# Keys and values of the memory as exact products, the second convolution block by block, and splits six units ahead

## What was changed

- The weights of the keys (4 units) and of the values (4 units) are no longer split. They are read from the ring as float32 and meet the memory in one exact product in place of three. The memory is copied once by ScalarE and has no low part any more.
- The second convolution (`conv_b`) runs one block of 128 channels at a time, eight times, where it ran in four pairs. Six blocks stand at the g2 gates 2 to 7, one after the split for yc 1, one after that for yc 5.
- The taps of the first convolution are skipped at four places and made up at the first g2 gates.
- A unit may be split when it is up to six units ahead of what TensorE has done (it was four), still at most two splits ahead.
- VectorE gets 42 more semaphore increments that nobody waits for in the dense part.

```diff
--- before.py
+++ after.py
@@ -75,6 +75,7 @@
 MEAN_AFTER = 4
 TAIL, HEAD = T, T + NSAMP
 LAST = 3
+TAPS_FIRST = 1
 SCORES = [0, 1, 2, 3, 8, 4, 5, 6, 7, 9]
 BRANCHES = [(2, "yc"), (0, "ya"), (1, "yb")]
 SEG_A = K_A - 1 + DSEQ
@@ -215,11 +216,11 @@
         for n in range(JC):
             p.step([(l, "q", n)], (l, "q", n), split=True)
         for n in range(H_C):
-            p.step([(l, "k", n)], (l, "k", n), split=True)
+            p.step([(l, "k", n)], (l, "k", n))
         for m in range(2):
             p.tile(l, "v", m)
         for c in range(4):
-            p.step([(l, "v", m) for m in range(2)] if c == 3 else [], (l, "v", c), split=True)
+            p.step([(l, "v", m) for m in range(2)] if c == 3 else [], (l, "v", c))
         turns_of = [(p.next_bank + n) % BANKS for n in range(BANKS)]
         for n in range(2):
             p.tile(l, "ss", n, bank=turns_of[n])
@@ -403,11 +404,11 @@
         merged = place("merged", [P, KT, 2 * T], arena_at + 4 * off[0], F32R)
         v = cut(JB * T)
         ua, ig, ig_flat = blocks_of(v, JA, LEN_A), blocks_of(v, JB, T), v
-        v, meml = share(JB * T, ("meml", KT, N_MEM))
+        v = cut(JB * T)
         pT, aa = blocks_of(v, 5, 2 * N_MEM), blocks_of(v, JB, T)
         v, oTh = share(JC * T, ("oTh", JC, T))
-        v, memh, hgh = share(JB * T, ("memh", KT, N_MEM), ("hgh", JB, T))
-        rr = blocks_of(v, JB, T)
+        v, hgh = share(JB * T, ("hgh", JB, T))
+        rr, mem = blocks_of(v, JB, T), blocks_of(v, KT, N_MEM)
         gg_flat = cut(JB * T)
         gg = blocks_of(gg_flat, JB, T)
         sa_flat = cut(JA * T)
@@ -488,7 +489,7 @@
         evac = [sem(f"evac{b}") for b in range(BANKS)]
         x_in, par_in = sem("x_in"), sem("par_in")
         xt_in = [sem("xt_in0"), sem("xt_in1")]
-        memh_ready, meml_ready = sem("memh_ready"), sem("meml_ready")
+        mem_ready = sem("mem_ready")
         xtl_ready, xn_ready, xn_half = sem("xtl_ready"), sem("xn_ready"), sem("xn_half")
         oh_ready = sem("oh_ready")
         sah_ready, sal_ready = sem("sah_ready"), sem("sal_ready")
@@ -596,7 +597,7 @@
         def near(u, step):
 
             return (plan.split[u] < sum(done <= step for done in split_steps) + AHEAD and
-                    u < sum(done <= step for done in plan.unit_done) + 2 * AHEAD)
+                    u < sum(done <= step for done in plan.unit_done) + SLOTS)
 
         def four_samples(v, q):
 
@@ -694,7 +695,7 @@
                 if u - SLOTS in plan.split:
                     sp.wait_ge(lo_done, plan.split[u - SLOTS] + 1)
                 elif u - SLOTS in mem_units:
-                    sp.wait_ge(meml_ready, mem_units.index(u - SLOTS) + 1)
+                    sp.wait_ge(mem_ready, mem_units.index(u - SLOTS) + 1)
                 elif u >= SLOTS:
                     sp.wait_ge(mm_done, plan.unit_done[u - SLOTS])
                 sp.dma_start(ring[:, u % SLOTS, :], stream[plan.stands_at.get(u, u)]).then_inc(slot_full[u % SLOTS], 16)
@@ -951,8 +952,8 @@
 
                         for m, u in enumerate(mem_units[2 * l:2 * l + 2]):
                             slot_wait(act, u)
-                            act.copy(memh[:, 4 * m:4 * m + 4].rearrange("p a b -> p (a b)"), ring[:, u % SLOTS, :])\
-                                .then_inc(memh_ready, 1)
+                            act.copy(mem[:, 4 * m:4 * m + 4].rearrange("p a b -> p (a b)"), ring[:, u % SLOTS, :])\
+                                .then_inc(mem_ready, 1)
                     made(l, "za", 2 * n + 1)
                     frees(act.activation(sg[:, n], bank(l, "za", 2 * n + 1)[:, 0:T], ACT.Sigmoid,
                                          bias=col(l, "b_in", ZA_G + n)), l, "za", 2 * n + 1)
@@ -1037,7 +1038,6 @@
                 split_for(tile_of(l, "yc", KT - 1).done)
 
                 act.wait_ge(spl_ready, 1)
-                act.wait_ge(meml_ready, 2 * (l + 1))
                 for n in range(JB):
                     made(l, "rg", n)
                     frees(act.activation(rr[:, n], bank(l, "rg", n)[:, 0:T], ACT.Sigmoid,
@@ -1326,19 +1326,17 @@
                .then_inc(spl_ready, 1)
 
             for l in range(DEPTH):
-                def conv_b(j0):
-
-                    for j in (j0, j0 + 1):
-                        emptied(dve, l, "zb", j)
+                def conv_b(j):
+
+                    emptied(dve, l, "zb", j)
                     for k in range(K_B):
-                        for j in (j0, j0 + 1):
-                            w = col(l, "w_conv_b", K_B * j + k)
-                            for out, in_ in ((cb[:, j, 0:SEQ], zb[:, j, k:k + SEQ]),
-                                             (samp(cb[:, j, SEQ:T]), seg_b(j, k, DSEQ))):
-                                if k == 0:
-                                    ins = dve.tensor_scalar(out, in_, w, col(l, "b_conv_b", j), ALU.mult, ALU.add)
-                                else:
-                                    ins = mac(out, in_, w, out)
+                        w = col(l, "w_conv_b", K_B * j + k)
+                        for out, in_ in ((cb[:, j, 0:SEQ], zb[:, j, k:k + SEQ]),
+                                         (samp(cb[:, j, SEQ:T]), seg_b(j, k, DSEQ))):
+                            if k == 0:
+                                ins = dve.tensor_scalar(out, in_, w, col(l, "b_conv_b", j), ALU.mult, ALU.add)
+                            else:
+                                ins = mac(out, in_, w, out)
                         if k < K_B - 1:
                             link(ins)
                         else:
@@ -1347,14 +1345,6 @@
 
                 dve.wait_ge(hist_ready, HIST * (l + 1))
                 for j in range(JA):
-                    if j == 3:
-
-                        for n, u in enumerate(mem_units[2 * l:2 * l + 2]):
-                            dve.wait_ge(memh_ready, 2 * l + n + 1)
-                            dve.tensor_tensor(meml[:, 4 * n:4 * n + 4].rearrange("p a b -> p (a b)"),
-                                              ring[:, u % SLOTS, :],
-                                              memh[:, 4 * n:4 * n + 4].rearrange("p a b -> p (a b)").bitcast(F32),
-                                              ALU.subtract).then_inc(meml_ready, 1)
                     split_at(l, "za", 2 * j + 1)
                     filled(dve, l, "za", 2 * j)
                     emptied(dve, l, "za", 2 * j + 1)
@@ -1409,21 +1399,27 @@
                         largest(n)
                     if key == (l, "zg", 5):
                         probabilities()
+                    if key not in ((l, "zb", 4), (l, "zb", 5), (l, "zg", 0), (l, "zg", 5)):
+                        tap(taps.pop(0))
+                for _ in range(TAPS_FIRST):
                     tap(taps.pop(0))
-                for k in taps:
-                    tap(k)
                 def samples_lo(q):
 
                     dve.wait_ge(oh_ready, (H_C + 2) * l + H_C + q + 1)
                     frees(dve.tensor_tensor(four_samples(oTl, q), diagonal(bank(l, "ot", q)),
                                             four_samples(oTh, q).bitcast(F32), ALU.subtract), l, "ot", q)
 
+                blocks_b = list(range(JB))
                 for n in range(KT):
                     split_at(l, "g", 2, n)
-                    if n == 3:
+                    if n == 1:
+                        tap(taps.pop(0))
                         samples_lo(0)
-                    if n in (0, 1, 2, 6):
-                        conv_b({0: 0, 1: 2, 2: 4, 6: 6}[n])
+                    for _ in range((2, 1, 1)[n] if n < 3 else 0):
+                        if taps:
+                            tap(taps.pop(0))
+                    if 2 <= n < KT:
+                        conv_b(blocks_b.pop(0))
                     if n == MEAN_AFTER + 1:
                         filled(dve, l, "mean", 0)
                         dve.wait_ge(conv_a_tap, K_A * (l + 1))
@@ -1452,6 +1449,8 @@
                     dve.wait_ge(lna_sig, JA * l + j + 1)
                     dve.tensor_tensor(sa[:, j], sa[:, j], sg[:, j], ALU.mult).then_inc(lna_done, 1)
                 split_at(l, "yc", 5)
+                conv_b(blocks_b.pop(0))
+                assert not blocks_b and not taps
                 for n in range(KT):
                     split_at(l, "yc", n)
                     filled(dve, l, "yc", n)
@@ -1567,6 +1566,8 @@
                         emptied(dve, l, "u", f)
                         if f:
                             hidden_lo(f - 1)
+                            for _ in range(2):
+                                dve.sem_inc(dve_placed, 1)
                     hidden_lo(FT - 1)
                     split_for(last_rows(l, "down", FT))
                     residual(2 * l + 1, l, "down")
@@ -1843,20 +1844,21 @@
                 for n in range(JC):
                     blocks((l, "q", n), xTh, xTl, T)
 
-                pe.wait_ge(meml_ready, 2 * (l + 1))
+                pe.wait_ge(mem_ready, 2 * (l + 1))
                 for n in range(H_C):
```

(17 more changed lines are left out.)

## The computation

```python
z = x @ w_in + b_in                       # z_a, z_b, z_g, q, z_m
u = z_a[..., :D_A] * sigmoid(z_a[..., D_A:])
y_a = silu(layer_norm(conv31(u))) @ w_a_out
c_b = conv4(z_b)                          # second convolution, 1024 channels
y_b = (rg_lru(c_b) * gelu(z_g)) @ w_b_out
kv = mem_prompt @ w_mem_kv[l]             # keys and values of 256 memory tokens
y_c = softmax(q @ k.T / sqrt(128)) @ v @ w_c_out
merged = g[0] * y_a + g[1] * y_b + g[2] * y_c
return merged @ w_mix_out
```

## Baseline

| what | value |
|---|---|
| median time | 1917.92 us |
| the profiled execution | 1920.39 us, span 1918.6 us, granted clock 0.978 |
| TensorE (PE) busy | 1806.6 us, 94% |
| VectorE (DVE) busy | 1454.7 us, 76% |
| ScalarE (ACT) busy | 1050.2 us, 55% |
| low parts, L589 on VectorE | 234 of 1224 ns, 285.3 us |
| high parts, L583 on ScalarE | 234 of 1046 ns, 243.5 us |
| first convolution, 256 columns, L1192 on VectorE | 576 of 383 ns, 180.0 us |

### Profiler output for the unedited kernel

One profiled execution on the slowest core, in us unless ns is written; L12 is line 12 of the kernel. 1 busy time (PEld: TensorE's weight loads), 2 busy tenths in 40 slices (PEclk: granted clock), 3 DMA queues, 4 the chain that ended last, 5 costly groups with the idle time before them and its releaser, 6 DMA issues.

```text
span 1918.6 us, 30252 instructions
## 1 busy us (share of the span) xinstructions
PE 1806.6 (94%) x11495; PEld 1564.9 (82%) x11496; DVE 1454.7 (76%) x2067; ACT 1050.2 (55%) x1191; POOL 132.1 (7%) x159
## 2 busy tenths in 40 slices
PE   7998999899999999899979999999999999999993
PEld 7887899799987989789957777878787888888782
DVE  6998686665535899868576667888888888886766
ACT  4453654534334535374354566677777676765553
POOL 1110000000000111000012001020202020100000
PEclk9999999999999999999989999999999999999997
DMA  7564344344443554534336669999999999996763
GB/s 265 201 227 180 110 143 145 111 175 154 144 143 114 192 202 167 188 134 142 132 137 254 270 250 390 360 354 357 348 355 351 362 347 376 331 384 218 277 241 90
DMA packets 119393, 447.10 MB, mean 233 GB/s; under 512 B 11056, under 2 KB 11184, under 8 KB 118784
## 3 DMA queue, kind: packets, MB, share of 16 engines
q1 hardware_dynamic: 112288, 424.45, 59.9%
q0 software_dynamic: 7008, 21.34, 3.5%
HBM read 435.68 MB, written 12.67 MB: 234 GB/s over the span
## 4 chain that ended last, share of the span: by engine, by line
PE 39%; issue 4%; DVE 3%; ACT 2%; DMA 2%; SPq 0%; POOLq 0%; DVEq 0%; ACTq 0%; POOL 0%
PE psum L2053 11%; PE psum L2054 11%; PE psum L2055 11%; PE psum L2077 2%; ACT wph L639 2%; DMA e_ring<-experts 1%; DVE wpl L645 1%; PE psum L1767 1%; PE psum L2109 1%; PE psum L2118 1%; DVE hT L1711 0%; DMA out_acc<-arena,rows_out 0%; DVE stats L1201 0%; DVE arena L1704 0%; DMA x<-out_acc 0%
## 5 line engine op out<-in xcount | busy, mean ns | idle before, releaser
L645 DVE TENSOR_TENSOR wpl<-e_ring,wph 128x2048 fp32r<-128x2048 f32 x269 | 607.3, 2291 | 95.0 <-ACT wph L639 93.8
L639 ACT CAST wph<-e_ring 128x2048 fp32r<-128x2048 f32 x269 | 502.3, 1904 | 136.9 <-DMA e_ring<-experts 68.9
L589 DVE TENSOR_TENSOR wl<-ring,wh 128x1024 fp32r<-128x1024 f32 x234 | 285.3, 1224 | 202.6 <-ACT wh L583 201.8
L1781 PE MATMUL psum<-xTh,wh 128*128 128x320 f32 x1184 | 377.4, 319 | 38.7 <-DVE wl L589 22.8
L1782 PE MATMUL psum<-xTl,wh 128*128 128x320 f32 x1184 | 371.8, 314 | 0.0
L1783 PE MATMUL psum<-xTh,wl 128*128 128x320 f32 x1184 | 371.6, 314 | 0.0
L583 ACT CAST wh<-ring 128x1024 fp32r<-128x1024 f32 x234 | 243.5, 1046 | 156.6 <-PE psum L1802 71.2
L2053 PE MATMUL psum<-wph,xe 128*128 128x512 f32 (+1 forms) x768 | 296.3, 386 | 9.2 <-issue 5.3
L2054 PE MATMUL psum<-wph,xe 128*128 128x512 f32 (+1 forms) x768 | 291.0, 379 | 0.0
L2055 PE MATMUL psum<-wpl,xe 128*128 128x512 f32 (+1 forms) x768 | 289.6, 377 | 0.0
L1781 PEld LDWEIGHTS psum<-xTh,wh 128*128 128x128 f32 x1184 | 227.8, 192 | 51.5 <-DVE wl L589 32.1
(11 more groups left out here) (323 smaller groups left out, 2260.9 us busy)
## 6 DMA issues: line engine op xcount, KB each, us to landing
e_ring<-experts SPq DMA_DIRECT2D x264, 1024.0 KB, 6.0
ring<-stream SPq DMA_DIRECT2D x274, 512.0 KB, 3.2
lnp<-rows POOLq DMA_DIRECT2D x4, 1024.0 KB, 6.0
x<-x POOLq DMA_DIRECT2D x3, 512.0 KB, 5.6
arena<-x0T SPq DMA_DIRECT2D x2, 640.0 KB, 5.9
o_a<-arena POOLq DMA_DIRECT2D x2, 540.0 KB, 8.1
o_k<-arena POOLq DMA_DIRECT2D x2, 512.0 KB, 6.4
o_v<-arena POOLq DMA_DIRECT2D x2, 512.0 KB, 8.4
```

Source lines behind the costliest of these rows:

```text
L589: dve.tensor_tensor(wl[:, q % SPLITS, :], ring[:, u % SLOTS, :], wh[:, q % SPLITS, :].bitcast(F32), ALU.subtract).then_inc(lo_done, 1)
L639: act.copy(wph[:, SLOT_OF[m % NPOS], :], ring_place(m).rearrange("p u c -> p (u c)")).then_inc(hi_e, 1)
L645: dve.tensor_tensor(wpl[:, s, :], ring_place(m).rearrange("p u c -> p (u c)"), wph[:, s, :].bitcast(F32), ALU.subtract).then_inc(lo_e, 1)
L1781: pe.matmul(out, h[:, k], hi[:, k], start=(k == 0), stop=False)
```

## A guess before measuring

The prediction took nearly full VectorE to hold up TensorE in the mixing parts. Layer 1 gains 12 less 4, 8 us; layer 2, with less regular waits, 5 us; in all 13 us, giving 1905 us, range 1892 to 1919 us.

## Measured

Slower: a run takes 1.1% more time than it did.

The changed kernel takes 1937.36 us, the median of four runs (1935.93 to 1944.41), beside 1918.57 us of the kernel before in the same comparison. The ratio is 1.0108, with a 95% interval of 1.0082 to 1.0134: 18.8 us slower. The forecast was 1905 us (1892 to 1919).

The account below looks back on a forecast made before the run.

Parts of the forecast that it names:

- ten subtractions, 12.2 us per layer: In each layer's mixing part, the change takes ten subtractions of 1.22 us, 12.2 us, off VectorE.
- two long waits: TensorE's waits of 2.96 and 3.94 us for a low part in the mixing part; 6 us expected to go.
- 3 us of clock: Stretch after the long waits, granted clock 0.77 instead of 1.00: 3 us per layer expected to go with them.
- 3 us of shorter waits: Between the long waits in the mixing part: about 3 us of shorter waits and pacing expected to go per layer.
- The move of two convolution blocks into the yc stage: Two of eight second-convolution blocks go towards a stretch where VectorE has only 3.07 us of work; no separate gain given.
- The cost of exact products: Keys and values on TensorE: keys 3.1 us more, values 0 to 1 us more, 4 us per layer in the sum.
- The bad case: TensorE sets the pace, waits move to later rg products, exact products cost 6 us per layer: 1930 us; slower, chance 0.10.

## Review

### Why the prediction was wrong

**The main cause.** The largest single piece of the loss, about 9 of 19 us, is the moved taps: five taps of the width-31 convolution, 12.3 us of VectorE per layer, were moved from before the g2 gates to behind their splits. Put back before the gates in the changed kernel, with all else left as changed, they give 1928.78 us, 8.6 us less than 1937.36 us. With the second convolution in its old pairs the same move is worth as much: 1935.72 us with the taps moved and 1927.26 us with them first, 8.5 us. Made alone to the kernel before, it costs 24.4 us (1941.29 us, ratio 1.0127, interval 1.0110 to 1.0143). The 8.5 and the 24.4 us include the attention's first low part, which moved with the taps in those runs, from the fourth g2 gate to the second; its place was not tried alone.

The single blocks, too, can be read in two pairs of runs: 1928.78 against 1927.26 us with the taps first and 1937.36 against 1935.72 us with them moved, 1.5 and 1.6 us. With taps and pairs in their old order and only exact products and six units ahead left, 8 to 9 us of the loss remain (1927.26 us, ratio 1.0044). These two act together: up to the last branch of layer 2 the exact products alone cost 0.4 us, six units ahead alone 1.9 us, and both 7.8 us (923.4 against 915.6 us). Why they cost more together stays open.

The mechanism of the taps is in VectorE's own order. Its timeline before, with the idle time before an instruction and the releaser in brackets (L1192 are the taps, eight instructions each, and the later blocks; L589 are low parts):

```profile
148.15 12.41 DVE L1192 SCALAR_TENSOR_TENSOR arena<-arena,par 128x256 f32<-128x256 f32 x40
160.48 2.36 DVE L589 TENSOR_TENSOR wl<-ring,wh 128x1024 fp32r<-128x1024 f32 x2
163.50 1.23 DVE L589 TENSOR_TENSOR wl<-ring,wh 128x1024 fp32r<-128x1024 f32 x1 [0.67 <-ACT wh L583]
```

and after:

```profile
153.22 4.94 DVE L1192 SCALAR_TENSOR_TENSOR arena<-arena,par 128x256 f32<-128x256 f32 x16
163.67 1.23 DVE L590 TENSOR_TENSOR wl<-ring,wh 128x1024 fp32r<-128x1024 f32 x1 [5.51 <-ACT wh L584]
164.82 4.95 DVE L1192 SCALAR_TENSOR_TENSOR arena<-arena,par 128x256 f32<-128x256 f32 x16
169.68 1.22 DVE L590 TENSOR_TENSOR wl<-ring,wh 128x1024 fp32r<-128x1024 f32 x1
170.81 2.45 DVE L1192 SCALAR_TENSOR_TENSOR arena<-arena,par 128x256 f32<-128x256 f32 x8
...
176.89 2.46 DVE L1192 SCALAR_TENSOR_TENSOR arena<-arena,par 128x256 f32<-128x256 f32 x8
```

Before, the last five taps filled 148 to 160.5 us, while TensorE finished the zg products and the softmax's transposes. After, VectorE stood still for 5.5 us with five taps left, because the next thing in its order was a low part whose weight ScalarE had not rounded yet. The taps ended at 179.3 instead of 160.5 us, and everything behind them, the second convolution and the mean, came late. The Trainium skill, "PSUM — Partial Sum Buffer", section "Engine vs sequencer instructions", says that VectorE's queue is strictly first in, first out. The trace agrees: for those 5.51 us no tap overtook the waiting subtraction.

**The step that failed.** The prediction took ten subtractions, 12.2 us per layer, off VectorE and counted 12 us per layer as won on TensorE: 6 us of two long waits, 3 us of clock and 3 us of shorter waits. It had no term for the taps that wait behind a split, nor for new waits in its sum. The work went: VectorE is busy 19.3 us less. But TensorE did not gain by it. With keys and values split again in the changed kernel, so that VectorE has the 12.2 us per layer back, TensorE's waits for the mean and before the rg products stayed at 4.12 and 3.28 us, and the time fell to 1932.82 us. Its waits for low parts in the first 1000 us (us in total, times, longest) were then:

```profile
PE psum L1789 <- DVE wl L590: 12.3, 18, 2.2
```

They were 22.8 us before the change and 10.3 us after it, so about 10 of the 12.5 us saved there came from the new order and the distance, and 2 us from the work taken off. VectorE's own waits for ScalarE's rounded weights, in the first 1000 us, before and after (us in total, times, longest):

```profile
DVE wl L589 <- ACT wh L583: 201.8, 125, 10.2
```

```profile
DVE wl L590 <- ACT wh L584: 234.5, 126, 12.9
```

VectorE is busy 19.3 us less while the stages up to the last branch of layer 2 last 16.2 us longer, and 32.7 us of that stands here as more waiting for ScalarE. The largest single stop between 50 and 228 us is 9.75 us, before the first zb weight at 72.06 us. ScalarE waited there for the weight itself:

```profile
70.99 1.04 ACT L584 CAST wh<-ring 128x1024 fp32r<-128x1024 f32 x1 [6.40 <-DMA ring<-stream]
```

A split weight gives its ring slot back when its low part is made, an unsplit one only when TensorE is done with it. So the loads of the next stage now start at TensorE's pace, and VectorE, with taps still to do, stood in front of them. With keys and values split again this stop is gone, and the later waits of 4.12 and 3.28 us are the same: no cost of the stop itself shows on TensorE.

**The forecast waits for low parts did shrink, and others came.** The prediction put both long waits down to three pairs of blocks of the second convolution. Only the second, 3.94 us, came behind these; the first, 2.96 us, ended with the low part that stands behind the last five taps, at 160.48 us in the lines above. TensorE's waits in the first 1000 us before:

```profile
PE psum L1781 <- DVE wl L589: 22.8, 19, 3.9
```

and after:

```profile
PE psum L1782 <- DVE wl L590: 10.3, 16, 1.1
PE psum L1782 <- DVE arena L1192: 8.2, 2, 4.1
PE psum L1977 <- DVE arena L1458: 6.6, 2, 3.3
PE psum L1782 <- DVE oTl L1409: 5.6, 2, 2.9
```

The prediction counted 6 us and 3 us per layer off these, at most 18 us in two layers; 12.5 us went. It then counted 3 us per layer from a clock that would no longer fall. But 17.7 us of waits came new or grew: 8.2 for the mean, 6.6 before rg, 2.9 more for the attention's low part (5.6 against 2.7). The clock fell after them just as it had after the old ones, 0.73 from 195 to 210 us and 0.80 from 225 to 240 us, where the rg products of layer 1 took 2.7 us longer (11.2 against 8.5 us).

**The move of two convolution blocks into the yc stage was counted as a gain.** I read 3.07 us of VectorE work between 225 and 240 us as room. But the last block stands before the yc stage's multiplications, which free the PSUM banks of the rg products: it runs from 221.8 to 224.6 us, the first multiplication follows, and the first rg product starts at 225.15 us. The room lay behind the point where TensorE needed the result. With all taps first and the blocks left at these places, TensorE still waited 5.02 us before yc and 2.43 us before rg. It reached yc at 201.6 us there, 8.1 us sooner than with the old pairs (209.7 us), and then took 19.2 instead of 14.3 us up to rg and 10.0 instead of 8.5 us in the rg products. So the blocks, with the attention's low part made earlier, win at the g2 gates what the two late ones lose behind them; single blocks with all eight before yc were not tried.

**The cost of exact products was somewhat high.** Forecast were 4 us per layer, 3.1 us more for keys and 0 to 1 us for values; measured were 2.5 us for both (27.2 against 24.7 us). What they are worth depends on the rest: alone, they move the last branch of layer 2 by only 0.4 us (916.0 against 915.6 us), where TensorE's waits for low parts are 18.5 us against 22.8 us before; inside the changed kernel, splitting keys and values again wins 4.7 us (927.1 against 931.8 us), which is about twice the 2.5 us, so there VectorE's freed time gives nothing back. The Trainium skill, "FP8 and Floating Point Precision", section "TensorE Precision Notes", gives true FP32 four passes. The trace agrees: 13.8 us / 32 = 0.43 us for a product of 256 columns, against 0.113 us from one fp32r product to the next, a factor of 3.8.

**The bad case was named and priced too low.** It had the waits move to the rg products, 1930 us, and being slower had one chance in ten. Its own terms, 6 us per layer and 2 us of new waits, add up to 14 us, or 1932 us. The new wait there was 3.3 us per layer, but the price lacked the taps. The forecast had no term for the skipped taps at all, though the diff shows them; they were the dearest single piece of the change.

**Six units ahead.** The forecast gave them no time. Alone they cost 5.1 us (ratio 1.0022, interval 1.0012 to 1.0032); going back to four in the changed kernel wins nothing (1939.70 us). Beside exact products and the old order, they go with a wait of 6.96 us for the attention's low part. So their worth depends on the order around them.

### What to carry to other kernels

On an engine that works in order, a piece of work that waits for nobody belongs in front of the instruction that waits, not behind it: ask of each moved piece what the engine will stand before when it gets there. Time freed on a busy engine is worth nothing until one has found the place where another engine waits for it; here VectorE was busy 19.3 us less and the kernel took 18.8 us longer. And when a weight is no longer copied out of its buffer, count when that buffer comes free, since the loads behind it will start later.

### What the runs showed that was not expected

- 12.2 us of VectorE work per layer made no difference that shows: with keys and values split again the waits for the mean and before rg in the changed kernel stayed at 4.12 and 3.28 us, and the time fell from 1937.36 to 1932.82 us, by about what TensorE was spared.
- The kernel with exact keys and values alone took 1010.6 us from the last branch of layer 2 to the end, where the kernel before took 1003.0 us, and the others 1001.7 to 1006.0 us, over the same instructions of the experts. Its granted clock between 1000 and 1100 us was 0.93 against 0.97, but that does not explain it: the changed kernel had 0.91 in this window, which lies some 16 us earlier in its work, and took 1002.4 us. What starts this was not tried.
- The length of the wait before the rg products does not by itself tell how they run. In the changed kernel a wait of 3.30 us was followed by rg products of 11.2 us from first to last start in layer 1, and a wait of the same length by 8.5 us, the old pace, in layer 2. With all taps first, waits of 2.43 and 2.29 us were followed by 10.0 and 10.1 us.
